# A hybrid encoder step on eight cores: later chains in the written orders, constants in the order of their use, and weighted sums three score tiles behind

## The chip, the cores and the metric

One Trainium2 chip, all 8 cores, one launch. Each core runs the same program on its own data, without talking to the others. The metric is device time in microseconds, of the slowest core. An engine is TensorE (PE), VectorE (DVE), ScalarE (ACT), GpSimd (POOL) or SyncE (SP); SP and POOL issue the DMAs.

## The reference

One layer of a streaming encoder on 4 prompt streams of 4096 frames and 32 running streams of 32 frames with 2048 cached frames each. Cut to what matters:

```python
h = rmsnorm(x, g_mix)
qa, ka, va, qr, kr, vr, g_ret, gate_a, gate_r = split(h @ w_in)          # 8 heads
qa, ka = rmsnorm per head half;  qr, kr = rotary(qr, kr)
o_a = softmax(q1 k1) v - lam * softmax(q2 k2) v      # two maps, chunk-causal; running streams also see the cache
o_a = rmsnorm(o_a, g_sub) * (1 - lam_init)
o_r = rmsnorm(retention(qr, kr, vr), g_rn) * silu(g_ret)                  # chunk recurrence with decay
x = x + (sigmoid(gate_a) * o_a + sigmoid(gate_r) * o_r) @ w_o
x = x + SwiGLU(rmsnorm(x));  x = x + sigmoid(rmsnorm(x) @ w_ple_gate) * (p @ w_ple)
```

The new keys, values and retention states are outputs too.

## The kernel before, in words

A prompt stream is shared by two cores. Each core has 17 own blocks of 128 tokens: 16 prompt blocks, and one that holds 4 running streams of 32 frames. For keys and values of the same stream it also projects the 16 "other" blocks of its partner. `attention_phase` runs over 8 heads of 17 steps (u = 17 h + t); `output_phase` (output projection, SwiGLU, the last gate) follows and is not touched.

**TensorE's order** is written out ahead by `tensor_order()`. It interleaves two lists so that both advance at the same share of their matmul columns. The fill items of a step are the projections O, X and Y (four parts each, `project`, L618), the transposes of the normalised x in the first head (H, `turn_normed`, L628), the turns of keys, queries and merged blocks (T, TM), and the retention (R, MS). The attention items are, for each score tile, S (`scores`, L705; 128 queries by 256 keys, both maps) and V (`weigh`, L733, the weighted sum). Tile P belongs to the prompt; C is a half (1024 frames) of a running stream's cache (L713 and L740, with L716 for the stream's own keys). `attention_items()` (L94) puts V of tile k behind S of tile k + AHEAD. Score tiles have three PSUM banks in turn (two in the first head, `banks_of_scores`), so S of tile n + 3 waits for the exponential of tile n, as V of tile n does. The exponentials lie in a ring of four tiles, PT.

**The other engines' orders** come from `follow_order()` (L185). Each piece of work that follows a TensorE item (table FOLLOW, L174) is placed at that item's end plus a lag in units of US = 2200 columns, and everything is sorted. Each engine then works strictly in this order. The names that matter here:

- exponential of a score tile: ACT, L825 (`weights`), 0.1 units behind S.
- X: D1 (DVE, squares and sums of queries and keys, L936, L939), N (ACT, `scales`, L841 and L845, the reciprocal roots), D2 (DVE, `normalise`, L945 and L951), KO (POOL, the keys to be stored). D3 (DVE, `rotate`, L957) and SW (POOL, `swing`, L1153) are the rotary and read cosT and sinT.
- Y: L1 (ACT, L851), LS (POOL, `gate_sum`, L1189), L2 (ACT, `gate_values`, L856), G (DVE and POOL, gates), SG (POOL, the swish with grns).
- V of a block's last tile: E (DVE, `block_end`, L1054 to L1072), EN (ACT, `block_scale`, L862 and L865), MX (DVE, `block_merge`, L1081 and L1089). A merged block is turned (L639) no earlier than 8.0 units after V.
- K0 (DVE, `constants`, L912 on): lambda and the scaled gains. POOL's whole order stands behind a wait for it, and so does L1 of ScalarE.
- first head: SQ (ACT, L783), HB (DVE, `normalise_x`, L901), HE (evictions of hT).

**The last head's cache.** `load_cache(n)` (L1141, POOL) fills one of two buffers (KcT and Vc) with half n as soon as the weighted sum of half n - 2 is done. `attention_tiles()` decides where the C tiles stand: `put_halves` puts them at block ends, from a due count of prompt tiles (the eighth head: 90 + 6 c for half c).

**The start.** SP issues the loads of x, then all constants, then the outputs and x blocks of the steps; x blocks sit in five buffers (NX), so x5 on can only be asked for when x0 on is normalised.

The lines that set the orders before, word for word:

```python
AHEAD = 2
HALF_FIRST, HALF_STEP, HALF_STEP_LAST = 90, 13, 6
...
for name, lag in FOLLOW.get(kind, ()):
    if len(key) < 3 or name == "E" or item[3] == 7:
        order.append((end + lag * US, (name,) + (key if name == "E" else key[:2])))
order.append((5.0 * US, ("K0",)))
order.sort(key=lambda x: x[0])
```

Of the kernel before, what the change touches and what calls it, by code (L numbers as in the profile page):

```python
# [14 lines left out]
NH = 8  # L15
# [6 lines left out]
NOWN = 17  # L22
# [10 lines left out]
WX, WO_, WY = 0, 320, 512  # L33
AHEAD = 2
US = 2200
LEAD = 8
HALF_FIRST, HALF_STEP, HALF_STEP_LAST = 90, 13, 6

# [33 lines left out]
def attention_tiles():  # L72


    tiles, n = [], 0
    halves = [(136 * h + HALF_FIRST + (HALF_STEP if h < NH - 1 else HALF_STEP_LAST) * c, h, c) for h in range(NH) for c in range(8)]

# [40 lines left out]
def tensor_order():  # L118
# [48 lines left out]
    while merged:  # L167
# [6 lines left out]
FOLLOW = {"O": (("Oe", 0.1),),  # L174
          "X": (("Xe", 0.1), ("SW", 1.2), ("D1", 1.8), ("D3", 3.0), ("N", 3.6), ("D2", 4.6), ("KO", 5.2)),
          "Y": (("Ye", 0.1), ("VA", 1.2), ("L1", 1.2), ("LS", 2.2), ("L2", 4.0), ("G", 5.4), ("SG", 6.4)),
          "T": (("Te", 0.2),),
          "R": (("Re", 0.2), ("Rd", 0.2), ("SB", 0.8), ("RQ", 2.2), ("RN", 4.0)),
          "MS": (("Md", 0.2),),
          "V": (("E", 0.5), ("EN", 3.0), ("MX", 4.5)),  # L180
          "TM": (("TMe", 0.3),),
# [10 lines left out]
def follow_order():  # L192

    order = []
    for end, item in TENSOR:
# [9 lines left out]
        for name, lag in FOLLOW.get(kind, ()):  # L205
            if len(key) < 3 or name == "E" or item[3] == 7:
                order.append((end + lag * US, (name,) + (key if name == "E" else key[:2])))
    order.append((5.0 * US, ("K0",)))
    order.sort(key=lambda x: x[0])

    merge_at = [at for at, item in order if item[0] == "MX"]
    n, moved = 0, []
# [69 lines left out]
TURN_BANKS = (SCORE_BANKS[2], SUM_BANKS[1])  # L282
NX, NB = 5, 4
OWN_BY_SCALAR = 0
GA_RING, R_RING, Q_RING = 12, 11, 11
# [94 lines left out]
def attention_phase(st, nc, sem, sb, psum, ident, epsT, mixT, W, wo_in, w_o, ckT, cvp, sr, w_in, g_q, g_k, g_sub, g_rn, lam_q, lam_k, c_cos,  # L380
# [85 lines left out]
    xt_in = [sem("xt_in%d" % k) for k in range(NX)]  # L466
    scr_out = [slots("scr_own", HT_SLOTS), slots("scr_oth", HT_SLOTS)]
    mrow_in, tri_in, rot_set = sem("B_mrow_in"), sem("B_tri_in"), sem("B_rot_set")
    w_got, kc_in, vc_in, k_out, v_out = [slots(n, 2) for n in ("w_in", "kc_in", "vc_in", "k_out", "v_out")]
# [53 lines left out]
    with nc.Block() as block:  # L523
        def sync_engine(e):
            q = Need(e)
# [26 lines left out]
            e.dma_start(out=gvec, in_=bc_rows(g_mix.tensor, 0, D)).then_inc(gm_in, 16)  # L552
            for n in range(1, NX):
                load_x(n)
            def write_keys(u):
# [3 lines left out]

            for dst, src in [(cosT[:, :, :, :], c_cos), (sinT[:, :, :, :, :], c_sin), (dec[:, :, :], c_dec), (cat[:, :, :], c_cat),  # L560
                             (rdec[:, :, :], c_rdec), (chn[:, :, :], c_chn), (ov[:, :], c_ov), (smask[:, :], c_smask),
                             (gsubs[:, :], bc_rows(g_sub.tensor, 0, 128)), (grns[:, :], bc_rows(g_rn.tensor, 0, NH * 128)),
                             (kf[:, 0, :], bc_rows(lam_q.tensor, 0, 128)), (kf[:, 1, :], bc_rows(lam_k.tensor, 0, 128))]:
                e.dma_start(out=dst, in_=src).then_inc(consts_in, 16)
            for j in range(3):
                e.dma_start(out=G[:, j, :], in_=bc_rows((g_k if j else g_q).tensor, 0, 64)).then_inc(consts_in, 16)
            load_x(NX)
# [3 lines left out]
            for u in range(NSTEP):  # L571
                h, t = divmod(u, NOWN)
                if u < NOWN:
                    load_x(2 * u + NX + 2)
                    store_hT(u + 1, 1)
                    load_x(2 * u + NX + 3)
                    store_hT(u + 1, 0)
                tok = slice(t * 128, (t + 1) * 128)
                if u:
# [190 lines left out]
        def scalar_engine(e):  # L770
# [45 lines left out]
            def weights(kind, h, i, g):  # L816
# [9 lines left out]
                elif g == 0:  # L826
                    e.activation(out=PT[:, n % 4, s:s + w], in_=bank(b, 0, w), func=AF.Exp, scale=0.125).then_inc(exp_done, 1)
                else:
                    q.wait_ge(consts_in, 16 * 15)
                    e.activation(out=PT[:, n % 4, s:s + w], in_=bank(b, 0, w), func=AF.Exp, scale=0.125,  # L830
                                 bias=smask[:, i // 2:i // 2 + 1]).then_inc(exp_done, 1)
# [58 lines left out]
        def vector_engine(e):  # L890
# [19 lines left out]
            def constants():  # L910
                q.wait_ge(consts_in, 16 * 15)
                e.tensor_tensor(out=An[:, :], in0=kf[:, 0, :], in1=kf[:, 1, :], op=ALU.mult).then_inc(lprod_done, 1)  # L912
# [42 lines left out]
            def rotate(h, t):  # L955
                u, n = 17 * h + t, 3 if t < SAMP else 2
                e.tensor_tensor(out=rt1[:, 0:n, :].rearrange("p j (a b) -> p j a b", a=2),  # L957
                                in0=bass.AP(z, (u % 2) * 960 + ZQ + 128, [[1920, 128], [192, n], [32, 2], [1, 32]]),
# [171 lines left out]
        def gpsimd_engine(e):  # L1130
# [18 lines left out]
            def swing(h, t):  # L1149
                u, n = 17 * h + t, 3 if t < SAMP else 2  # L1150
                q.wait_ge(proj_drained, fill_no("X", h, t) + 1)
                q.wait_ge(rot_done, u - 1)
                e.tensor_tensor(out=rt2[:, u % 2, 0:n, :].rearrange("p j (a b) -> p j a b", a=2),  # L1153
# [68 lines left out]

            e.dma_start(out=mrow[:, :], in_=c_mrow).then_inc(mrow_in, 16)
            e.dma_start(out=tri[:, :, :], in_=c_tri).then_inc(tri_in, 16)
            for k in range(0, 8, 2):
                load_weights(0, k)
            e.memset(V[:, :, :, 128:130], 1.0)
            e.memset(Vc[:, :, :, 128:130], 1.0)
# [620 lines left out]
```

## Time and profile before

| what | value |
|---|---|
| time, three runs | 2226.98 us median (2226.77 to 2228.98) |
| profiled execution, its own time | 2233.03 us |
| span of its slowest core (core 5) | 2231.5 us |
| spans of all cores | 2214.9 to 2231.5 us |
| mean granted TensorE clock | 0.984 to 0.987 on six cores, 0.972 and 0.973 on cores 4 and 5 |
| busy, core 5 | PE 2056.5, DVE 1461.1, ACT 1322.1, POOL 896.5 us |
| attention phase, core 5 | to about 1544 us; output phase behind it |

Views used: the page (busy time by engine), the stretches (busy time and granted clock by window), the waits (who waited for what, in total), the timeline (single instructions, with the idle time before each and what ended it), and the DMA issues. A time in a timeline row is the start in us from the start of the span, the second number its length; the bracket is the engine's idle time before it. In a row "A <- B", A is the instruction that waited and B the one that ended the wait. Line numbers are those of the kernel before; in the changed kernel ScalarE's and TensorE's lines lie 15 higher.

### The profile page before, as it was taken

The page shows a single profiled execution, that of the slowest core. Times are in us where ns is not written, and L with a number is a line of the kernel's source. Part 1 is how long each engine was busy: PE and PEld are TensorE (multiplying, and loading weights), DVE is VectorE, ACT ScalarE, POOL GpSimd, SP SyncE. Part 2 cuts the span into 40 slices and gives each one's busy share as a digit, 9 for nine tenths or more (in the row PEclk, how much of TensorE's full clock was granted, in tenths as well). Part 3 has the DMA queues.
Part 4 walks back from the last instruction along what each step waited for, and adds up shares of the span by engine and source line. Part 5 has one row for each costly group of instructions (what it writes and reads, how often), then busy time and mean ns, then how long its engine had stood idle before and what let it go on. Part 6 is the DMA issues. An engine that isn't in the chain of part 4 may idle for free. (4 is left out here: it accounts for less than half of the span.)

```text
span 2231.5 us, 59583 instructions; the slowest of 8 cores (2214.9 to 2231.5 us)
## 1 busy us (share of the span) xinstructions
PE 2056.5 (92%) x16682; PEld 1286.6 (58%) x16682; DVE 1461.1 (65%) x3999; ACT 1322.1 (59%) x3118; POOL 896.5 (40%) x1757
## 2 busy tenths in 40 slices
PE   2878999999999999999999999896999999999998
PEld 1456766666666666666666667564444555555444
DVE  3978787678768777877877876852434444444464
ACT  3878877777776877876777777784531111111164
POOL 2834655555555554555555555532000000000036
PEclk9999999999999999999999999998878999999999
DMA  8743764366355365356446447426813123322023
GB/s 229 208 124 98 131 120 87 87 113 107 75 119 96 84 118 107 84 113 105 90 101 117 86 96 123 83 37 101 186 46 52 25 29 43 43 34 34 1 58 122
DMA packets 203103, 206.99 MB, mean 93 GB/s; under 512 B 80416, under 2 KB 141216, under 8 KB 202656
## 3 DMA queue, kind: packets, MB, share of 16 engines
q0 software_dynamic: 111360, 73.61, 26.9%
q1 hardware_dynamic: 91424, 129.58, 19.5%
q8 instruction: 145, 2.38, 0.4%
q14 instruction: 174, 1.43, 0.2%
HBM read 240.03 MB, written 36.70 MB: 124 GB/s over the span
## 5 line engine op out<-in xcount | busy, mean ns | idle before, releaser
L618 PE MATMUL psum<-W,hT 128*128 128x512 bf16 (+1 forms) x3200 | 906.1, 373 | 17.9 <-DMA W<-w_in 13.6
L825 ACT ACTIVATE PT<-psum 128x512 bf16<-128x512 f32 x1088 | 624.9, 601 | 83.9 <-PE psum L705 76.5
L733 PE MATMUL psum<-V,PT 128*128 128x129 bf16 x4352 | 428.3, 221 | 64.6 <-ACT PT L825 52.4
L733 PEld LDWEIGHTS psum<-V,PT 128*128 128x128 bf16 x4352 | 322.4, 98 | 251.1 <-issue 111.7
L705 PE MATMUL psum<-QTz,KT 128*128 128x256 bf16 x2176 | 418.6, 274 | 6.8 <-ACT PT L825 6.6
L618 PEld LDWEIGHTS psum<-W,hT 128*128 128x128 bf16 x3200 | 278.7, 98 | 73.0 <-issue 22.0
L1628 ACT ACTIVATE sgC<-psum 128x436 bf16<-128x436 f32 (+1 forms) x110 | 58.7, 533 | 409.2 <-PE psum L1539 409.2
L705 PEld LDWEIGHTS psum<-QTz,KT 128*128 128x128 bf16 x2176 | 191.1, 98 | 144.5 <-issue 13.6
L1689 DVE TENSOR_TENSOR x<-psum,x 128x1024 f32<-128x1024 f32 x136 | 166.4, 1224 | 100.9 <-PE psum L1553 99.7
L1539 PE MATMUL psum<-mixT,Wu 128*128 128x436 bf16 (+1 forms) x880 | 186.3, 356 | 2.0 <-DVE actT L1682 2.0
L1539 PE MATMUL psum<-mixT,Wg 128*128 128x436 bf16 (+1 forms) x880 | 187.4, 358 | 0.0
L1553 PE MATMUL psum<-Wd,actT 128*128 128x512 bf16 x748 | 181.9, 381 | 4.6 <-DVE x L1689 4.6
L1682 DVE TENSOR_TENSOR actT<-psum,sgC 128x436 bf16<-128x436 f32 (+1 forms) x110 | 67.1, 610 | 166.7 <-PE psum L1539 166.2
L1173 POOL CAST V<-z 128x128 bf16<-128x128 f32 x128 | 42.7, 334 | 316.7 <-ACT Eg L814 316.6
L1469 POOL DMA_DIRECT2D Wg<-w_g x11 | 9.9, 901 | 342.6 <-PE psum L1539 327.2
L1153 POOL TENSOR_TENSOR rt<-z,sinT 128x192 f32<-128x192 f32 (+1 forms) x136 | 87.4, 643 | 127.6 <-ACT Eg L810 91.7
L1539 PEld LDWEIGHTS psum<-mixT,Wg 128*128 128x128 bf16 x880 | 88.0, 100 | 87.1 <-issue 6.0
L1539 PEld LDWEIGHTS psum<-mixT,Wu 128*128 128x128 bf16 x880 | 87.8, 100 | 82.5 <-issue 2.9
L1553 PEld LDWEIGHTS psum<-Wd,actT 128*128 128x128 bf16 x748 | 72.5, 98 | 87.8 <-issue 9.4
L1161 POOL TENSOR_TENSOR kf<-kn,G 128x128 f32<-128x128 f32 x136 | 73.4, 540 | 82.2 <-DVE kn L945 77.6
L1201 POOL TENSOR_TENSOR sg<-sa,grns 128x128 f32<-128x128 f32 x136 | 64.7, 476 | 68.7 <-DVE sa L973 65.5
L945 DVE TENSOR_TENSOR kn<-z,rs 128x384 f32<-128x384 f32 (+1 forms) x136 | 75.4, 554 | 23.7 <-ACT rs L845 23.4
(160 smaller groups left out, 3704.0 us busy)
## 6 DMA issues: line engine op xcount, KB each, us to landing
hT<-hT_scr SPq DMA_DIRECT2D x231, 256.0 KB, 3.4
W<-w_in POOLq DMA_DIRECT2D x32, 512.0 KB, 7.4
KcT<-ckT POOLq DMA_DIRECT2D x64, 256.0 KB, 6.0
Vc<-cvp POOLq DMA_DIRECT2D x64, 256.0 KB, 7.4
mixT<-x_own SPq DMA_DIRECT2D x17, 512.0 KB, 4.5
v_own<-zy SPq DMA_DIRECT2D x136, 64.0 KB, 2.6
k_own<-kf SPq DMA_DIRECT2D x136, 64.0 KB, 2.3
xtc<-x_own SPq DMA_DIRECT2D x17, 512.0 KB, 8.1
```

Of the source, the lines that this page charges most:

```text
L618: mm = e.matmul(bank(b, 0, w), lhsT=hT[:, u % HT_SLOTS, 1 if kind == "O" else 0, kt, :], rhs=W[:, h % 2, kt, c0:c0 + w], start=(kt == 0), ...
L705: mm = e.matmul(bank(b, k * 256, (k + 1) * 256), lhsT=KT[:, h % 2, 2 * g + k, :], rhs=queries, start=(k == 1 or g < i), stop=True, skip_gr ...
L733: mm = e.matmul(bank(ob, m * 129, (m + 1) * 129), lhsT=PT[:, n % 4, k * 256 + m * 128:k * 256 + (m + 1) * 128], rhs=V[:, h % 2, 2 * g + k, ...
L825: e.activation(out=PT[:, n % 4, 0:w], in_=bank(b, 0, w), func=AF.Exp, scale=0.125).then_inc(exp_done, 1)
L945: e.tensor_tensor(out=kn[:, 0:n, :].rearrange("p j (c d) -> p j c d", c=2), in0=bass.AP(z, (u % 2) * 960 + ZQ, [[1920, 128], [192, n], [64 ...
L1153: e.tensor_tensor(out=rt2[:, u % 2, 0:n, :].rearrange("p j (a b) -> p j a b", a=2), in0=bass.AP(z, (u % 2) * 960 + ZQ + 160, [[1920, 128], ...
L1161: e.tensor_tensor(out=kf[:, u % 2, :], in0=kn[:, 1, :], in1=G[:, 1:3, :].rearrange("p c d -> p (c d)"), op=ALU.mult).then_inc(kf_done, 1)
L1201: e.tensor_tensor(out=sg[:, u % 4, :], in0=sa[:, u % 2, :], in1=grns[:, h * 128:(h + 1) * 128], op=ALU.mult).then_inc(sg_done, 1)
L1539: mm = e.matmul(banks(ring, k, 0, c1 - c0), lhsT=w[:, slab % 2, kt, (f % 2) * 128:(f % 2 + 1) * 128], rhs=hT2[:, kt, c0:c1], start=(kt == ...
L1553: mm = e.matmul(banks("P", k, n * 512, (n + 1) * 512), lhsT=actT[:, g % 2, fl, b * 128:(b + 1) * 128], rhs=Wd[:, g % 2, fl, n * 512:(n + 1 ...
L1682: e.tensor_tensor(out=actT[:, g % 2, fl, c0:c1], in0=banks("U", k, 0, c1 - c0), in1=sg[:, n % 2, 0:c1 - c0], op=ALU.mult).then_inc(drained ...
L1689: e.tensor_tensor(out=x1[:, b, :], in0=banks("P", k), in1=x1[:, b, :], op=ALU.add).then_inc(drained["P"][k % 2], 1)
```

## The change

Four edits. The weighted sum stands three score tiles behind its scores. The chains behind X, Y and V are later in the orders: N, D2, KO, L2, G, SG, EN and MX by 0.6 to 1.0 units. The last head's cache halves stand in pairs, 15 prompt tiles apart. At the start SP asks for the 13 small constants right after x1, for the first four steps' rows of the rotary tables after x2, and for the rest (the tables' other 13 steps and grns of the heads 1 to 7, 2.4 MB) in the second step; K0 stands far earlier in DVE's order; POOL asks for the weights ahead of tri and mrow.

```diff
-AHEAD = 2
+AHEAD = 3
-HALF_FIRST, HALF_STEP, HALF_STEP_LAST = 90, 13, 6
+HALF_FIRST, HALF_STEP, HALF_PAIR = 90, 13, 15
-    halves = [(136 * h + HALF_FIRST + (HALF_STEP if h < NH - 1 else HALF_STEP_LAST) * c, h, c) for h in range(NH) for c in range(8)]
+    halves = [(136 * h + HALF_FIRST + (HALF_STEP * c if h < NH - 1 else HALF_PAIR * (c // 2)), h, c) for h in range(NH) for c in range(8)]
 FOLLOW = {"O": (("Oe", 0.1),),
-          "X": (("Xe", 0.1), ("SW", 1.2), ("D1", 1.8), ("D3", 3.0), ("N", 3.6), ("D2", 4.6), ("KO", 5.2)),
-          "Y": (("Ye", 0.1), ("VA", 1.2), ("L1", 1.2), ("LS", 2.2), ("L2", 4.0), ("G", 5.4), ("SG", 6.4)),
+          "X": (("Xe", 0.1), ("SW", 1.2), ("D1", 1.8), ("D3", 3.0), ("N", 4.6), ("D2", 5.4), ("KO", 6.0)),
+          "Y": (("Ye", 0.1), ("VA", 1.2), ("L1", 1.2), ("LS", 2.2), ("L2", 4.6), ("G", 6.2), ("SG", 7.2)),
-          "V": (("E", 0.5), ("EN", 3.0), ("MX", 4.5)),
+          "V": (("E", 0.5), ("EN", 4.0), ("MX", 5.5)),
-    order.append((5.0 * US, ("K0",)))
+    order.append((-1.2 * US, ("K0",)))
...
-            for n in range(1, NX):
-                load_x(n)
+            load_x(1)
+            for dst, src in [(kf[:, 0, :], bc_rows(lam_q.tensor, 0, 128)), (kf[:, 1, :], bc_rows(lam_k.tensor, 0, 128)),
+                             (dec[:, :, :], c_dec), (cat[:, :, :], c_cat), (rdec[:, :, :], c_rdec), (chn[:, :, :], c_chn),
+                             (ov[:, :], c_ov), (smask[:, :], c_smask), (gsubs[:, :], bc_rows(g_sub.tensor, 0, 128)),
+                             (grns[:, 0:128], bc_rows(g_rn.tensor, 0, 128))]:
+                e.dma_start(out=dst, in_=src).then_inc(consts_in, 16)
+            for j in range(3):
+                e.dma_start(out=G[:, j, :], in_=bc_rows((g_k if j else g_q).tensor, 0, 64)).then_inc(consts_in, 16)
+            def load_tables(t0, t1):
+                e.dma_start(out=cosT[:, t0:t1, :, :], in_=c_cos[:, t0:t1, :, :]).then_inc(tab_in, 16)
+                e.dma_start(out=sinT[:, t0:t1, :, :, :], in_=c_sin[:, t0:t1, :, :, :]).then_inc(tab_in, 16)
+            load_x(2)
+            load_tables(0, TAB)
+            load_x(3)
+            load_x(4)
...
+                if u == 1:
+                    load_tables(TAB, NOWN)
+                    e.dma_start(out=grns[:, 128:], in_=bc_rows(g_rn.tensor, 128, (NH - 1) * 128)).then_inc(tab_in, 16)
...
             def rotate(h, t):
                 u, n = 17 * h + t, 3 if t < SAMP else 2
+                q.wait_ge(tab_in, 16 * (2 if u < TAB else 5))
...
-            e.dma_start(out=mrow[:, :], in_=c_mrow).then_inc(mrow_in, 16)
-            e.dma_start(out=tri[:, :, :], in_=c_tri).then_inc(tri_in, 16)
             for k in range(0, 8, 2):
                 load_weights(0, k)
+            e.dma_start(out=tri[:, :, :], in_=c_tri).then_inc(tri_in, 16)
+            e.dma_start(out=mrow[:, :], in_=c_mrow).then_inc(mrow_in, 16)
```

`swing` (POOL) gets the same wait for the tables as `rotate`, and the two waits for the constants count 13 loads, not 15.

**SP at the start.** Before, behind x0, ident, g_mix and four more x blocks (xt lies in mixT):

```order
L542 DMA mixT<-x_oth 128x1024
L564 DMA cosT<-c_cos 128x1632
L564 DMA sinT<-c_sin 128x3264
L564 DMA dec<-c_dec 128x56
L564 DMA cat<-c_cat 128x16
```

Changed, the rows around x2, the third of the x blocks:

```order
L562 DMA G<-g_q 128x64
L562 DMA G<-g_k 128x64 x2
L544 DMA mixT<-x_oth 128x1024
L566 DMA cosT<-c_cos 128x384
L567 DMA sinT<-c_sin 128x768
L544 DMA mixT<-x_own 128x1024
L544 DMA mixT<-x_oth 128x1024
```

All small constants (of which G is the last) now stand ahead of x2, and four of the seventeen steps of the tables ahead of x3 and x4; before, whole tables and small constants stood behind x4.

**ScalarE in the middle of a head (fifth head, the step of the stall that the prediction looks at).** PT is an exponential, lnu and rsu are EN of a block, zy, z and the Eg that reads psum are evictions, Eg<-Eg,one is L1 and Eg<-Eg is L2. Before:

```order
L813 ACTIVATE zy<-psum 128x256
L814 ACTIVATE Eg<-psum 128x256
L825 ACTIVATE PT<-psum 128x512
L851 ACTIVATE Eg<-Eg,one 128x384
L862 ACTIVATE lnu<-ssu,el 128x1
L865 ACTIVATE rsu<-lnu 128x1
L807 ACTIVATE z<-psum 128x448
L825 ACTIVATE PT<-psum 128x512
L856 ACTIVATE Eg<-Eg 128x256
L825 ACTIVATE PT<-psum 128x512 x2
```

Changed:

```order
L866 ACTIVATE Eg<-Eg,one 128x384
L840 ACTIVATE PT<-psum 128x512
L822 ACTIVATE z<-psum 128x448
L840 ACTIVATE PT<-psum 128x512
L871 ACTIVATE Eg<-Eg 128x256
L877 ACTIVATE lnu<-ssu,el 128x1
L880 ACTIVATE rsu<-lnu 128x1
L840 ACTIVATE PT<-psum 128x512 x2
```

The block's lnu and rsu now stand behind one eviction, two exponentials and L2 that they stood ahead of or beside.

**TensorE in the last head, behind the fifteenth prompt block.** mrow and KT rows are prompt scores, KcT and Vc rows a cache half. Before:

```order
L713 MATMUL psum<-QTz,KcT 128x64 x8
L733 MATMUL psum<-V,PT 128x129 x4
L716 MATMUL psum<-QTz,KT 128x64
L733 MATMUL psum<-V,PT 128x129 x4
L713 MATMUL psum<-QTz,KcT 128x64 x8
L740 MATMUL psum<-Vc,PT 128x129 x16
L713 MATMUL psum<-QTz,KcT 128x64 x8
L740 MATMUL psum<-V,PT 128x129 x2
L716 MATMUL psum<-QTz,KT 128x64
L740 MATMUL psum<-Vc,PT 128x129 x16
```

Changed:

```order
L728 MATMUL psum<-QTz,KcT 128x64 x8
L748 MATMUL psum<-V,PT 128x129 x4
L728 MATMUL psum<-QTz,KcT 128x64 x8
L748 MATMUL psum<-V,PT 128x129 x4
L731 MATMUL psum<-QTz,KT 128x64
L748 MATMUL psum<-V,PT 128x129 x4
L720 MATMUL psum<-QTz,KT 128x256 x2
L755 MATMUL psum<-Vc,PT 128x129 x16
L720 MATMUL psum<-QTz,KT 128x256 x2
L755 MATMUL psum<-Vc,PT 128x129 x16
```

Three halves stood at this place, with only two buffers for them; now two stand here, as at each of the four places.

## Rows read from the trace of the kernel before

**Rows 1.** The page: busy time, share of the span and instructions, by engine, core 5.

```profile
PE 2056.5 (92%) x16682; PEld 1286.6 (58%) x16682; DVE 1461.1 (65%) x3999; ACT 1322.1 (59%) x3118; POOL 896.5 (40%) x1757
```

**Rows 2.** Stretch: length, busy PE, PEld, DVE, ACT, POOL, clock, DMA share, GB/s.

```profile
220.00:1440.00 1220.00, 1154.58 (x11063) 799.21 (x11061) 933.55 (x3079) 925.04 (x2275) 674.22 (x1440) 0.99 0.54 102
```

**Rows 3.** What engines waited for, 220 to 1440 us: total, times, longest.

```profile
ACT lns L841 <- DVE ss L939: 65.2, 56, 4.2
...
ACT lnu L862 <- DVE junkB L1072: 58.2, 60, 2.9
...
PE psum L733 <- ACT PT L825: 45.7, 51, 3.7
...
ACT Eg L856 <- POOL Eg L1189: 26.1, 29, 2.3
DVE kn L945 <- ACT rs L845: 22.8, 57, 1.0
```

**Rows 4.** Timeline of ScalarE, one stall of the fifth head: start, us, instruction, idle before.

```profile
859.49 0.29 ACT L862 ACTIVATE lnu<-ssu,el 128x1 f32<-128x1 f32 x1 [1.40 <-DVE junkB L1072]
```

**Rows 5.** Timeline of TensorE at the same place.

```profile
861.47 0.39 PE L733 MATMUL psum<-V,PT 128*128 128x129 bf16 x4 [1.31 <-ACT PT L825]
```

**Rows 6.** Timeline of TensorE in the fourth head, no stall.

```profile
612.82 0.38 PE L705 MATMUL psum<-QTz,KT 128*128 128x256 bf16 x2
613.04 0.59 PE L618 MATMUL psum<-W,hT 128*128 128x512 bf16 x2
613.47 0.39 PE L733 MATMUL psum<-V,PT 128*128 128x129 bf16 x4
```

**Rows 7.** What TensorE waited for, 112 to 220 us.

```profile
PE psum L705 <- ACT PT L825: 6.6, 8, 1.5
```

**Rows 8.** Busy time and granted clock after the longest stall, core 5.

```profile
680.00:690.00 10.00, 6.28 (x45) 3.87 (x44) 7.41 (x23) 6.42 (x17) 3.97 (x10) 0.83 0.95 169
```

**Rows 9.** Timeline of ScalarE, the start: the fifth x block arrives.

```profile
28.44 1.06 ACT L783 ACTIVATE mixT<-mixT 128x1024 bf16<-128x1024 f32 x1 [1.49 <-DMA mixT<-x_oth]
```

**Rows 10.** Timeline of VectorE, the start.

```profile
46.17 0.29 DVE L912 TENSOR_TENSOR An<-kf 128x128 f32<-128x128 f32 x1 [18.67 <-DMA G<-g_k]
...
47.96 1.28 DVE L901 SCALAR_TENSOR_TENSOR mixT<-mixT,KcT 128x1024 bf16<-128x1024 f32 x1
```

**Rows 11.** Timeline of TensorE, the start.

```profile
32.99 1.65 PE L618 MATMUL psum<-W,hT 128*128 128x448 bf16 x4 [13.62 <-DMA W<-w_in]
...
49.39 1.01 PE L628 MATMUL psum<-ident,mixT 128*128 128x128 bf16 x8 [8.36 <-DVE mixT L901]
```

**Rows 12.** Timeline of GpSimd, the start.

```profile
47.27 0.59 POOL L1153 TENSOR_TENSOR rt<-z,sinT 128x192 f32<-128x192 f32 x1 [35.15 <-DVE gsubs L916]
```

**Rows 13.** DMA issues from 0 to 60 us: count, KB each, us to landing.

```profile
sinT<-c_sin SPq DMA_DIRECT2D x1, 1632.0 KB, 28.1
```

**Rows 14.** Timeline of the SP queue: an x block is asked for.

```profile
58.49 0.38 SPq L542 DMA_DIRECT2D mixT<-x_own  x1
```

**Rows 15.** Timeline of ScalarE: the same block is first read.

```profile
72.02 1.07 ACT L783 ACTIVATE mixT<-mixT 128x1024 bf16<-128x1024 f32 x1
```

**Rows 16.** Timeline of GpSimd, last head: the load of a cache half.

```profile
1504.35 0.55 POOL L1145 DMA_DIRECT2D KcT<-ckT  x1 [7.64 <-PE psum L740]
```

**Rows 17.** Timeline of TensorE, last head: the two waits for cached keys.

```profile
1514.19 0.39 PE L713 MATMUL psum<-QTz,KcT 128*128 128x64 bf16 x8 [1.23 <-DMA KcT<-ckT]
...
1523.08 0.59 PE L713 MATMUL psum<-QTz,KcT 128*128 128x64 bf16 x8 [5.64 <-DMA KcT<-ckT]
```

**Rows 18.** Busy time and granted clock around these waits, core 5.

```profile
1510.00:1518.00 8.00, 4.54 (x67) 3.51 (x65) 1.79 (x8) 3.71 (x8) 0.01 (x1) 0.94 0.66 74
1518.00:1526.00 8.00, 2.92 (x31) 2.83 (x32) 0.65 (x2) 0.80 (x2) 1.43 (x2) 0.50 0.58 68
```

**Rows 19.** Busy time and granted clock, first part of the output phase, core 5.

```profile
1560.00:1710.00 150.00, 145.18 (x692) 69.70 (x693) 65.91 (x64) 53.27 (x101) 3.59 (x5) 0.81 0.47 97
```

**Rows 20.** The same stretch on core 0.

```profile
1560.00:1710.00 150.00, 134.47 (x750) 67.40 (x749) 72.69 (x72) 53.44 (x101) 6.08 (x8) 0.99 0.52 101
```

More of the change, by code:

```diff
@@ L283 @@
 NX, NB = 5, 4
+TAB = 4
 OWN_BY_SCALAR = 0
@@ L467, in attention_phase @@
     scr_out = [slots("scr_own", HT_SLOTS), slots("scr_oth", HT_SLOTS)]
+    tab_in = sem("B_tab_in")
     mrow_in, tri_in, rot_set = sem("B_mrow_in"), sem("B_tri_in"), sem("B_rot_set")
@@ L558, in write_keys @@
                 e.dma_start(out=k_own[t * 128:(t + 1) * 128, h * 128:(h + 1) * 128], in_=kf[:, u % 2, :]).then_inc(k_out[u % 2], 16)
[L560 to L566, printed above, removed]
             load_x(NX)
@@ L828, in weights @@
                 else:
-                    q.wait_ge(consts_in, 16 * 15)
+                    q.wait_ge(consts_in, 16 * 13)
                     e.activation(out=PT[:, n % 4, s:s + w], in_=bank(b, 0, w), func=AF.Exp, scale=0.125,
@@ L910, in constants @@
             def constants():
-                q.wait_ge(consts_in, 16 * 15)
+                q.wait_ge(consts_in, 16 * 13)
                 e.tensor_tensor(out=An[:, :], in0=kf[:, 0, :], in1=kf[:, 1, :], op=ALU.mult).then_inc(lprod_done, 1)
@@ L1151, in swing @@
                 q.wait_ge(proj_drained, fill_no("X", h, t) + 1)
+                q.wait_ge(tab_in, 16 * (2 if u < TAB else 5))
                 q.wait_ge(rot_done, u - 1)
```

## The prediction

> **What bounds the kernel now.** First the page: TensorE is busy 92% of the span of 2231.5 us, no other engine over 65% [rows 1]. So time can only come out of TensorE's idle time or out of its clock. Next the busy time by stretch. In the body, 220 to 1440 us (heads 1 to 7, without the ends), TensorE works 1154.6 of 1220 us at a granted clock of 0.99 [rows 2]: 65.4 us are idle there. DVE and ACT are 77% and 76% busy, so no engine's sum of work sets the pace; it is waits.
>
> Third, what was waited for in the body [rows 3]. Of TensorE's 65.4 us, 45.7 us in 51 stalls (0.9 us each, longest 3.7) are a weighted sum that waits for an exponential of ACT. ACT itself stood still behind three of its own items: lns 65.2 us in 56 waits, lnu 58.2 in 60, the second Eg 26.1 in 29, all for inputs from DVE or POOL that were not there yet. It works in order, so an exponential whose scores are ready stands behind such a wait. One place shows it whole: ACT waits 1.40 us for a block's sum of squares before lnu at 859.49 [rows 4], and TensorE's weighted sum starts at 861.47 after 1.31 us of idling for an exponential queued behind it [rows 5].
>
> The start and the last head come last, from the timeline.
>
> **The change, part by part.** I make the sum against the profiled run's own 2233.03 us, which lies 6 us above the median of the three runs; the forecast is then moved down by 6.
>
> *The body.* The unit of the lags: two projection matmuls (1024 columns) take from 613.04 to 613.47, a score tile (512) from 612.82 to 613.04 [rows 6], 0.42 ns a column, so 2200 columns are 0.92 us. The items that ACT waited at move later by 1.0, 1.0 and 0.6 units: 0.92 us for lns and lnu, 0.55 us for the second Eg. If each wait shrinks by that and no more than its own size allows on average, 56 x 0.92 + 60 x 0.92 + 29 x 0.55 = 51.5 + 55.2 + 16.0 = 122.7 of 149.5 us go, 82%. TensorE's stalls that they cause would fall from 45.7 to 8.2 us.
> The weighted sum's later place gives less than a tile: S of tile n + 3 takes the score bank of tile n and so waits for the same exponential. What is gained is the distance from V's old place to that S: 0.22 us where V stands just ahead of S, 0.65 us with two projection matmuls between [rows 6]; over the order's columns 1152 on average, 0.48 us. If only this worked, it would take at most 51 x 0.48 = 24.5 us from 45.7. With both, about half of the 8.2 that are left goes too, 41.6 in all. I take the middle of 24.5 and 41.6, **-33 us**, because DVE and POOL, in whose lists the same lags change, can be late in new places.
> What can be late next: N moves by 1.0 unit but D2 behind it by 0.8 only, so DVE's kn, which already waits 22.8 us in 57 waits for rs [rows 3], waits up to 0.18 us longer each time, some 10 us. Queued behind it on DVE are E and the evictions of the turns, for which TensorE waits in its turn. DVE has 286 us free in the body [rows 2], so I charge less than half: **+4 us** (0 to +10). The merge comes 0.92 us later, but its turn is only due 8.0 units after V, against 5.5: 2.3 us are left. That is nothing.
>
> *The clock.* After the longest stall the clock was 0.83 for the ten microseconds of 680 to 690 [rows 8], 1.7 us at the most. A shorter stall should save a part: **-1 us** (0 to -1.7).
> Here a rule speaks against the change. The body is dense already, at 0.99 [rows 2], and would become denser, but in the output phase core 5 was granted 0.81 for 150 us in which TensorE was 97% busy [rows 19], while core 0, 90% busy, had 0.99 [rows 20]. The Trainium skill, page "TensorE: Matmul & The Clock Gate", Part 1, says to budget 1.95 GHz instead of 2.4 for dense matmuls kept up on all cores. By it the whole body would run at 0.81 and cost 0.22 us more for each of its 1220 us (worked out below), 271 us, so some 2457 us in all; the 0.99 of a body that is 95% busy does not agree. I charge nothing here, and keep the clock as a rival.
>
> *The first head, up to 220 us.* From 50 to 112 us DVE is the bound and loses no work. From 112 to 220 scores wait 6.6 us in 8 stalls for a bank [rows 7]; with two banks V's new place gives nothing, the later ACT items a part: **-2 us** (0 to -4).
>
> *The start.* TensorE begins its projections at 32.99, when the weights arrive (13.6 us of waiting, unchanged: POOL asks only 128 KB earlier), and then stands from 41.03 to 49.39 [rows 11] for the normalised x4. Yet x4 had been there since 28.44 [rows 9]. DVE normalised it only at 47.96, because K0 ahead of it waited 18.67 us for the last constant, until 46.17 [rows 10]; POOL's whole list started at 47.27, after 35.15 us of waiting for the same [rows 12]. The constants were late for standing behind the sine table, issued at 7.9 and landed 28.1 us later, at 36.0 [rows 13]. Now 406 KB of constants and 576 KB of tables stand ahead of x4. The 854 KB behind the sine table took from 36.0 to 46.2, 84 KB/us; 5584 KB in all of SP's queue had come by 36.0, 155 KB/us. So the constants cost 2.6 to 4.8 us, the tables 3.7 to 6.9, and x4 lands 6.3 to 11.7 us later, at 34.7 to 40.1. From its arrival to its transposes DVE and ACT need 3.4 us (an estimate from the blocks ahead of it), so TensorE goes on at 38 to 43.5, not 49.39, and 5.9 us to all of the 8.36 are gained. K0 now stands ahead of x2 and x3 on DVE, and should be done near 25 us; if it is late, it holds both. I take **-7 us** (-8.4 to -3).
> The rest of the tables, 2.4 MB, goes ahead of an x block that is asked for at 58.49 [rows 14] and first read at 72.02 [rows 15], 13.5 us. At 155 KB/us the rest takes 15 us. The block arrives late, or just so: **+1 us** (0 to +4).
>
> *The last head.* Of two loads the first was issued at 1504.35 [rows 16], and the second half's keys were there at 1514.19, 9.8 us later; TensorE waited 1.23 us there and 5.64 us at the next half, at 1523.08 [rows 17]. In the 16 us around it TensorE idled 8.5 us and had a clock of 0.50 in the second eight [rows 18], about 1.5 us more: 10 us lost. In pairs, the next two loads start when the pair's sums are done, and 14 to 16 prompt tiles of about 0.5 us lie between: 7 to 8 of 9.8 us are covered, three times. That costs 3 x 2.3 = 7 us: **-3 us** (-6 to +3).
>
> The sum: -33 + 4 - 1 - 2 - 7 + 1 - 3 = **-41 us**, so 2192 against 2233, and **2186 us** on the median's footing.
>
> **The rivals.** *The wait changes places.* S of tile n + 3 needs the exponential that V needed, so the stall may only be written against S; and DVE, held at kn, brings E and its sums of squares later, so that lnu moved by 0.92 us finds them late again. For it: DVE's 57 waits [rows 3] and a three-bank ring. Against it: DVE has a quarter of its time free. Then the body gives half of the 24.5 us, 12, the start 3 more: -15, 2212 us.
> *It does not do what it says.* V's place gives nothing, the lags move waits from ACT to DVE and back, and the tables (+4) and pairs (+3) eat the start: within 4 us of 2227. Against it: the items that move are just those at which ACT waited.
> *The clock pays.* Denser work draws 0.81, as core 5 got for 150 us of the output phase [rows 19], in part of the body. Each microsecond at 0.81 instead of 0.99 costs 0.99 / 0.81 - 1 = 0.22 us, so 41 / 0.22 = 185 us at that clock, a sixth of the body, take the gain away, and the kernel is slower from there on. With 300 us: +67 - 41, 2253 us. For it: cores 4 and 5, which end last, are the ones with the lower clock. Against it: 0.99 at 95% busy [rows 2], and 0.99 on core 0 [rows 20].
>
> **How the numbers follow.** Chances: the forecast 0.68, the changed wait 0.18, no effect 0.06, the clock 0.08. The forecast's own range comes from its terms: all at their good ends -41.6 - 1.7 - 4 - 8.4 - 6 = -62, 2165 us; a body at 24.5 and +4 at the tables, 2198. The range 2162 to 2213 takes in the first rival, and leaves out some 0.2: the other two and tails. A measurement of this kernel can tell 0.2%, 4.5 us, from no change; the runs before differ by 2.2. Faster: forecast and first rival, 0.86. Same 0.06, slower 0.08.
>
> **What would show it.** In the changed profile: ACT's waits at lns, lnu and the second Eg in the body down from 149.5 to below 50 us in all; TensorE's waits for an exponential, at V and S together, from 45.7 to 10 to 20 us, TensorE at 1185 or more of 1220 us in the body; K0 done before 30 us and the fifth block's transposes at 38 to 44 us; in the last head three waits of about 2 us for cached keys, none of 5. Wrong, if the ACT waits stay and only DVE's grow, if the stalls stand at S with their old sum, or if the body's clock falls below 0.95.

## The result, and the profile after

The change takes 2178.23 us (median of four runs, 2176.10 to 2180.06) against 2227.82 us before: a ratio of 0.9777, 95% interval 0.9760 to 0.9794, or 49.6 us less. The forecast was 41 us less, 2186, in a range of 2162 to 2213. The sum is near, but it is made of a body that gave more than forecast and a start that gave next to nothing. Some executions of several kernels in the experiments, of the kernel before too, had half or all of the chip at a lower granted clock and took 2330 to 2500 us; the times and ratios given here leave these out.

The page of the change, core 5 again (busy time, share of the span, instructions), to be held against [rows 1]:

```profile
PE 2016.2 (93%) x16682; PEld 1280.3 (59%) x16682; DVE 1462.2 (67%) x3999; ACT 1322.5 (61%) x3118; POOL 912.9 (42%) x1757
```

The counts of instructions are the same; TensorE is 40 us less busy with the same matmuls, of which a part is the clock of this core's output phase (below).

To see where the time went, each core's span is cut at four rows of the timeline: the second eviction of Y (ScalarE's Eg<-psum 128x256, L814 before, L829 after) of the first, the seventeenth and the last step of the attention phase, and the first matmul of the output phase. On the page core of the change, core 5, the first three are these rows (start, length, instruction):

```profile
57.04 0.38 ACT L829 ACTIVATE Eg<-psum 128x256 f32<-128x256 f32 x1
...
237.89 0.38 ACT L829 ACTIVATE Eg<-psum 128x256 f32<-128x256 f32 x1
...
1437.08 0.38 ACT L829 ACTIVATE Eg<-psum 128x256 f32<-128x256 f32 x1
```

Worked out so for all eight cores of each profiled run, in the mean (us):

| kernel | start | first head | body | last head's end | output |
|---|---|---|---|---|---|
| before | 50.8 | 181.2 | 1242.5 | 71.4 | 676.6 |
| the change | 49.9 | 181.6 | 1199.5 | 65.8 | 674.3 |
| e1 lags only | 50.1 | 184.9 | 1199.0 | 72.7 | 676.1 |
| e2 AHEAD and pairs | 51.1 | 180.4 | 1223.4 | 66.8 | 673.4 |
| e3 old start | 51.0 | 183.2 | 1200.8 | 66.5 | 672.0 |
| e4 pairs only | 50.6 | 183.0 | 1242.4 | 64.5 | 672.9 |
| e5 x first | 44.6 | 181.3 | 1199.6 | 65.3 | 676.0 |
| e6 AHEAD = 2 | 50.3 | 184.9 | 1198.0 | 66.7 | 674.8 |
| e7 merge's lags | 50.9 | 179.9 | 1234.1 | 71.6 | 671.9 |
| e8 norms' lags | 51.2 | 182.9 | 1215.6 | 70.7 | 680.0 |
| e10 x first, K0 later | 45.3 | 182.3 | 1199.1 | 66.1 | 674.1 |
| e11 D2 later | 50.3 | 181.1 | 1198.6 | 65.0 | 674.7 |
| e12 lags twice | 49.6 | 196.5 | 1217.4 | 68.7 | 673.6 |
| e13 x first, D2 later | 44.7 | 181.9 | 1198.8 | 66.0 | 673.7 |

The body is the sharpest of these: before, all eight cores lie within 1242.1 and 1243.6. The start is the bluntest: its cores lie between 46.9 and 53.5 before, 44.1 and 57.0 after. The output phase is some 12 us longer on a pair of cores that were granted 0.81 for a part of it, as cores 4 and 5 in the profile of before [rows 19]; such a stretch came and went between runs of one kernel and is not the change's.

**The body gave 43 us.** Its two windows, the same steps before and after (length, busy PE, PEld, DVE, ACT, POOL, clock, DMA share, GB/s). Before:

```profile
229.45:1471.66 1242.21, 1174.40 (x11255) 812.85 (x11253) 951.45 (x3144) 940.79 (x2317) 685.57 (x1463) 0.99 0.53 100
```

After:

```profile
237.89:1437.08 1199.19, 1161.31 (x11248) 815.66 (x11246) 943.20 (x3139) 939.81 (x2315) 700.38 (x1463) 1.00 0.54 104
```

TensorE's idle time fell from 67.8 to 37.9 us (length less busy), 29.9 us, and its busy time by 13.1 us for the same matmuls but a few records. In ten-microsecond windows the clock cost 6.8 us before and 1.7 after (the sum of length times what is missing to 1.00), so 5 of the 13 are the clock; the window after the longest stall of before [rows 8] has no counterpart any more. The other 8 us I can't resolve.

What waited in the body after (the waits, 238 to 1437 us: total, times, longest), to be held against [rows 3]:

```profile
DVE kn L960 <- ACT rs L860: 47.8, 47, 2.0
ACT lnu L877 <- DVE junkB L1088: 17.6, 24, 1.8
ACT lns L856 <- DVE ss L954: 16.0, 20, 1.8
PE psum L664 <- DVE orb L1036: 11.0, 12, 1.9
ACT Eg L871 <- POOL Eg L1206: 9.7, 11, 2.4
PE psum L664 <- DVE knb L966: 5.9, 5, 2.6
PE psum L748 <- DVE oa L1070: 4.7, 4, 1.5
PE psum L654 <- DVE mixb L1105: 4.2, 9, 1.0
...
PE psum L717 <- ACT PT L840: 1.9, 4, 0.6
```

ScalarE's three waits are down from 149.5 to 43.3 us. The 45.7 us of weighted sums that waited for an exponential are gone, and 1.9 us at the scores' mask (L717) is all that is left in these rows. In their place TensorE waits for VectorE: 11.0 for orb, 5.9 for knb, 4.7 for oa, 4.2 for mixb. VectorE itself stands 47.8 us at kn, twice as long as before.

**The start gave next to nothing.** SP, ScalarE, VectorE and TensorE of core 5, from their timelines. SP:

```profile
9.81 12.28 SPq L560 DMA_DIRECT2D grns<-g_rn  x1
...
24.28 0.55 SPq L544 DMA_DIRECT2D mixT<-x_oth  x1
```

ScalarE, the first read of that block (its squares, SQ), then that of x3, and the eviction of a turned block:

```profile
40.99 1.06 ACT L798 ACTIVATE mixT<-mixT 128x1024 bf16<-128x1024 f32 x1 [18.02 <-DMA mixT<-x_oth]
...
44.84 1.06 ACT L798 ACTIVATE mixT<-mixT 128x1024 bf16<-128x1024 f32 x1 [1.92 <-DMA mixT<-x_own]
...
46.58 1.01 ACT L809 ACTIVATE hT<-psum 128x1024 bf16<-128x1024 bf16 x1
```

VectorE, K0:

```profile
39.86 0.29 DVE L927 TENSOR_TENSOR An<-kf 128x128 f32<-128x128 f32 x1 [15.44 <-DMA G<-g_k]
```

TensorE, the second block's transposes, its first projection and the fifth block's transposes:

```profile
24.57 1.01 PE L643 MATMUL psum<-ident,mixT 128*128 128x128 bf16 x8 [5.40 <-DVE mixT L916]
47.73 1.65 PE L633 MATMUL psum<-W,hT 128*128 128x448 bf16 x4 [22.15 <-ACT hT L809]
...
57.05 0.61 PE L643 MATMUL psum<-ident,mixT 128*128 128x128 bf16 x8
```

SP stood 12.28 us in the issue of the tenth small constant, and asked for x2 at 24.28. ScalarE could read that block at 40.99 and x3 at 44.84. The first projection needs only the first two blocks, which TensorE had turned by 25.6; but ScalarE's eviction of one of them stands, in the written order, behind the squares of x2 and x3, and came at 46.58. So TensorE began to project at 47.73, not at 32.99 [rows 11]. On core 7 the same issue held SP for 7.85 us and the first projection began at 36.13. So core 5 lost 7.6 us at the first step, core 7 gained 9.4, and the mean of all cores moved by -0.9.

**The last head's end** gave 5.6 us in the mean. The waits from 1437 to 1503 us have 2.8 us for cached keys, in place of 1.23 and 5.64 at two tiles [rows 17]:

```profile
PE psum L728 <- DMA KcT<-ckT: 2.8, 2, 1.5
```

### The profile page after: what moved, and what is told of

Its sections match the earlier page's. It is cut to its first block and busy times, and to the rows that moved or that the text cites. A ratio compares the mean times of both kernels' runs of the same rounds, so it can differ in the third digit from the quotient of the medians.

```text
span 2177.0 us, 59592 instructions; the slowest of 8 cores (2165.8 to 2177.0 us)
## 1 busy us (share of the span) xinstructions
PE 2016.2 (93%) x16682; PEld 1280.3 (59%) x16682; DVE 1462.2 (67%) x3999; ACT 1322.5 (61%) x3118; POOL 912.9 (42%) x1757
## 5 line engine op out<-in xcount | busy, mean ns | idle before, releaser
L748 PEld LDWEIGHTS psum<-V,PT 128*128 128x128 bf16 x4352 | 329.4, 98 | 171.4 <-issue 24.2
L1570 PE MATMUL psum<-Wd,actT 128*128 128x512 bf16 x748 | 181.6, 381 | 4.3 <-DVE x L1706 4.3
L1556 PE MATMUL psum<-mixT,Wu 128*128 128x436 bf16 (+1 forms) x880 | 180.6, 348 | 3.4 <-DVE actT L1699 3.4
L1556 PE MATMUL psum<-mixT,Wg 128*128 128x436 bf16 (+1 forms) x880 | 180.6, 348 | 0.0
L1178 POOL TENSOR_TENSOR kf<-kn,G 128x128 f32<-128x128 f32 x136 | 89.3, 657 | 87.3 <-DVE kn L960 85.8
```

The source lines that it names most:

```text
L748: mm = e.matmul(bank(ob, m * 129, (m + 1) * 129), lhsT=PT[:, n % 4, k * 256 + m * 128:k * 256 + (m + 1) * 128], rhs=V[:, h % 2, 2 * g + k, ...
L1178: e.tensor_tensor(out=kf[:, u % 2, :], in0=kn[:, 1, :], in1=G[:, 1:3, :].rearrange("p c d -> p (c d)"), op=ALU.mult).then_inc(kf_done, 1)
L1556: mm = e.matmul(banks(ring, k, 0, c1 - c0), lhsT=w[:, slab % 2, kt, (f % 2) * 128:(f % 2 + 1) * 128], rhs=hT2[:, kt, c0:c1], start=(kt == ...
L1570: mm = e.matmul(banks("P", k, n * 512, (n + 1) * 512), lhsT=actT[:, g % 2, fl, b * 128:(b + 1) * 128], rhs=Wd[:, g % 2, fl, n * 512:(n + 1 ...
```

## The experiments

**e1: the lags alone.**

```diff
-          "X": (... ("N", 3.6), ("D2", 4.6), ("KO", 5.2)),
+          "X": (... ("N", 4.6), ("D2", 5.4), ("KO", 6.0)),
-          "Y": (... ("L2", 4.0), ("G", 5.4), ("SG", 6.4)),
+          "Y": (... ("L2", 4.6), ("G", 6.2), ("SG", 7.2)),
-          "V": (("E", 0.5), ("EN", 3.0), ("MX", 4.5)),
+          "V": (("E", 0.5), ("EN", 4.0), ("MX", 5.5)),
```

> The kernel before with the new lags of N, D2, KO, L2, G, SG, EN and MX and nothing else. Theory: the lags carry the body, since they take away ScalarE's waits that the exponentials stood behind (149.5 us in the body before); TensorE's 45.7 us of waits at the weighted sum fall to 10 to 20 us and the time by 25 to 38 us, to 2190 to 2203. Rival: a weighted sum that stands two tiles behind keeps most stalls, and only AHEAD = 3 ends them: the time falls by under 12 us.

Measured: 2187.8 to 2198.8 us, ratio 0.9855 (0.9821 to 0.9889), and a body of 1199.0 us: 43.5 us less than before, all that the whole change gives there. The waits in the body:

```profile
DVE kn L945 <- ACT rs L845: 53.6, 49, 2.1
...
ACT lnu L862 <- DVE junkB L1072: 23.0, 24, 2.4
...
ACT lns L841 <- DVE ss L939: 15.9, 17, 2.5
ACT Eg L856 <- POOL Eg L1189: 11.3, 16, 2.0
PE psum L733 <- ACT PT L825: 11.1, 15, 1.8
PE psum L649 <- DVE orb L1020: 9.6, 9, 2.1
```

The theory holds, with ScalarE's waits at 50.2 us and TensorE's at 11.1. The first head paid 3.7 us.

**e2: AHEAD = 3 and the pairs alone.**

```diff
-AHEAD = 2
+AHEAD = 3
-HALF_FIRST, HALF_STEP, HALF_STEP_LAST = 90, 13, 6
+HALF_FIRST, HALF_STEP, HALF_PAIR = 90, 13, 15
```

> The kernel before with AHEAD = 3 and the cache halves in pairs (three halves at one place can't stand with V three tiles behind: the third needs a buffer that only V of the first frees, and that V would stand behind it). Theory: V's place is worth at most 0.48 us a stall, so ScalarE's waits stay near 149.5 us in the body and TensorE's wait falls from 45.7 to 20 to 30 us, a part of it now at S; with 3 to 8 us from the last head the time falls by 15 to 30 us. Rival: V's place is what the body needed: TensorE's wait under 10 us and the time 40 us or more below.

Measured: 2201.1 to 2213.1 us, ratio 0.9907 (0.9871 to 0.9942), about 21 us less; the body 1223.4, 19.1 us less. The waits in the body:

```profile
ACT lns L841 <- DVE ss L939: 65.8, 59, 3.0
ACT lnu L862 <- DVE junkB L1072: 57.0, 59, 2.6
...
ACT Eg L856 <- POOL Eg L1189: 29.0, 37, 2.3
...
PE psum L705 <- ACT PT L825: 19.7, 29, 2.4
...
PE psum L705 <- ACT PT L827: 5.4, 5, 1.7
```

As expected: ScalarE waits as it did, and TensorE's wait stands at S (L705) now, 25.1 us of it, not 45.7 at V. Alone, AHEAD = 3 is worth 19 us; behind the lags, nothing: 43.5 with the lags alone against 43.1 with both.

**e3: the change with the old start.**

```diff
-    order.append((-1.2 * US, ("K0",)))
+    order.append((5.0 * US, ("K0",)))
...
+            for n in range(1, NX):
+                load_x(n)
+            for dst, src in [(cosT[:, :, :, :], c_cos), (sinT[:, :, :, :, :], c_sin), (dec[:, :, :], c_dec), (cat[:, :, :], c_cat),
...
```

> The kernel before with lags, AHEAD = 3 and pairs, and its own start (the change without the new order of the constants and without K0 earlier). Theory: the new start costs what the profile of the change shows at the first eviction of Y, 57.0 against 49.4 us, 7.6 us, and nothing gives it back, so this kernel is 6 to 10 us faster than the change, 2168 to 2172. Rival: the first head's other bounds absorb the late start, and the time is within 3 us of the change.

Measured: 2179.1 to 2183.3 us, ratio 0.9799 (0.9775 to 0.9823), no faster than the change. The theory fell, and not for the rival's reason: the 7.6 us of core 5 were that core's, and in the mean of the cores the first step ends at 51.0 with the old start and 49.9 with the new. Reading one core's start as the kernel's was the mistake. In the first head this kernel is 1.6 us slower than the change, and on every core (182.8 to 183.4 against 180.7 to 182.4), so the new start is worth that little there.

**e4: the pairs alone.** HALF_PAIR as in e2, AHEAD = 2.

> The kernel before with the cache halves of the last head in pairs, and nothing else. Theory: the pairs alone bring the last head (from the last eviction of Y to the first matmul of the output phase) from 71.4 to 66 or 67 us, as in all kernels that have them; body and start as before. Rival: AHEAD = 3, which came with the pairs in those kernels, covers the loads, and with two tiles the last head stays at 70 us or more.

Measured: 2220.09 us, one run; the last head's end 64.5 us (64.0 to 65.1 on the eight cores) against 71.4, the body unchanged at 1242.4. The pairs alone do it, and 6.9 us is more than the 3 forecast.

**e5: x first, then the constants.**

```diff
-    order.append((-1.2 * US, ("K0",)))
+    order.append((5.0 * US, ("K0",)))
-            load_x(1)
+            for n in range(1, NX):
+                load_x(n)
...
-            load_x(2)
             load_tables(0, TAB)
-            load_x(3)
-            load_x(4)
```

> The changed kernel with x1 to x4 ahead of the 13 small constants and of the tables' first four steps, and K0 at its old place in VectorE's order; the rest of the tables is still asked for in the second step. Theory: the new start lost because the small constants held up the SP queue and the x blocks behind them; with x first, the first projection starts near 33 us as before and the fifth block's transposes come at 38 to 44 us, 5 to 11 us before those of the kernel before: 12 to 18 us faster than the change, 2160 to 2166. Rival: the small loads slow the weights and the later x blocks wherever they stand, and the time is that of e3 or worse.

Measured: 2170.4 to 2177.2 us, ratio 0.9760 (0.9740 to 0.9781). The first step's eviction comes at 44.6 us in the mean, 5.3 before the change's; the slowest core's seventeenth step at 231.4, not 237.9. That is 6, not 12 to 18: I had again reckoned from core 5. Cores 0, 2, 5 and 6 are near 41, the others at 46 to 49. Where it was late, K0 was: VectorE of core 1,

```profile
42.76 0.29 DVE L925 TENSOR_TENSOR An<-kf 128x128 f32<-128x128 f32 x1 [11.15 <-DMA G<-g_k]
```

and of core 5:

```profile
36.19 0.29 DVE L925 TENSOR_TENSOR An<-kf 128x128 f32<-128x128 f32 x1 [4.07 <-DMA G<-g_k]
```

That K0 and the step came late together does not show that K0 held it; e10 tests that.

**e10: e5 with K0 behind the normalising of x4.** K0 at 6.0 units.

> The kernel with x1 to x4 ahead of the constants (e5) and K0 behind the normalising of x4 in VectorE's order. Theory: in e5 the first eviction of Y came at 40 to 42 us on some cores and at 46 to 49 on others, and on core 1 VectorE stood at K0 for the last constant until 42.76 with x4 already there; behind x4, K0 holds nobody on TensorE's way, so the eviction comes at 40 to 44 us on all cores and the slowest core's first step ends 3 to 6 us earlier: 2164 to 2169. Rival: the rotary, which waits for the tables, and GpSimd, whose list stands behind K0, are needed 3 us later anyway, and the seventeenth step ends no earlier than in e5 (226 us in the mean of the cores).

Measured: 2173.2 to 2176.0 us, ratio 0.9758 (0.9725 to 0.9790); first step 45.3 in the mean, on three cores still at 48 to 50, and the seventeenth at 227.6, not 225.9. The rival's reading: K0's place in VectorE's order isn't what makes these cores late. The timelines of core 1 show what does, the sixth x block, x5: ScalarE waited 7.78 us for it, the first step's eviction stands behind its squares in ScalarE's order, and TensorE waited 7.11 us for that eviction. ScalarE:

```profile
46.19 1.06 ACT L796 ACTIVATE mixT<-mixT 128x1024 bf16<-128x1024 f32 x1 [7.78 <-DMA mixT<-x_own]
...
48.28 0.37 ACT L827 ACTIVATE Eg<-psum 128x256 f32<-128x256 f32 x1
```

TensorE:

```profile
48.80 3.57 PE L631 MATMUL psum<-W,hT 128*128 128x512 bf16 x8 [7.11 <-ACT Eg L827]
```

On core 4 the squares came at 38.80 and the eviction at 40.89; on every core of e5 and e10 it follows them by 2.0 to 2.1 us. It did so in the kernel before too, on core 5:

```profile
47.41 1.06 ACT L783 ACTIVATE mixT<-mixT 128x1024 bf16<-128x1024 f32 x1 [0.26 <-DMA mixT<-x_own]
...
49.41 0.38 ACT L814 ACTIVATE Eg<-psum 128x256 f32<-128x256 f32 x1
```

SP asks for x5 behind the constants and the tables, in e10 at 31.73 on core 1 and at 27.41 on core 4; the 13 constants alone took its queue 22.5 and 20.8 us there, so behind the first five blocks they hold up the sixth. Why the cores differ stays open.

**e6: the change with AHEAD = 2.**

> The changed kernel with AHEAD = 2 again, all else as changed. Theory, formed after the first runs: with the lags, V's place is worth nothing more in the body (the lags alone gave 43.5 us there, all together 43.1), so the body stays at 1198 to 1202 us from the first to the last step's eviction of Y and the time within 5 us of the change; about 11 us of waits at V for an exponential come back, and as much goes from TensorE's waits for orb and knb. Rival: V's place is worth what it gave alone, 19 us in the body, and the time rises to 2190 or more.

Measured: 2179.6 to 2182.0 us, ratio 0.9794 (0.9777 to 0.9812); the body 1198.0. The theory holds: 10.4 us of waits at V return and the waits for orb and knb fall from 16.9 to 13.3:

```profile
PE psum L748 <- ACT PT L840: 10.4, 14, 1.9
PE psum L664 <- DVE orb L1036: 9.5, 9, 2.1
...
PE psum L664 <- DVE knb L966: 3.8, 3, 1.7
```

The other waits fell by less than 10.4, so this exchange doesn't add up to the body's 1.5 us in waits alone. What AHEAD = 3 does give is in the first head: 181.6 against 184.9, with no overlap between the cores of the two kernels (180.7 to 182.4, 183.6 to 186.0). How it does so is not settled.

**e7: the lags of EN and MX alone.**

> The kernel before with the later lags of EN and MX only (ScalarE's lnu and rsu, VectorE's merge). Theory: ScalarE's waits at lnu go (58 us of 149 in the body before), those at lns and the second Eg stay, so TensorE keeps the stalls behind these: 12 to 22 us of the body's 43 are gained. Rival: one of the three waits causes nearly all stalls; if it is lnu, 35 us or more are gained here, if not, under 8.

Measured: 2215.74 us, one run; the body 1234.1, 8.4 us less. lnu's wait is gone, lns took over and TensorE kept most of its wait:

```profile
ACT lns L841 <- DVE ss L939: 75.0, 47, 3.9
PE psum L733 <- ACT PT L825: 35.6, 43, 2.5
...
ACT lnu L862 <- DVE junkB L1072: 9.3, 16, 1.2
```

**e8: the lags of N, D2 and KO alone.**

> The kernel before with the later lags of N, D2 and KO only (ScalarE's lns and rs, VectorE's kn and knb). Theory: ScalarE's waits at lns go (65 us in the body before), those at lnu and the second Eg stay; 12 to 22 us of the body's 43 are gained, and the first head, where VectorE is the bound, pays 2 to 4 us. Rival: as for the merge's lags: 35 us or more if lns causes nearly all stalls, under 8 if it causes few.

Measured: the body 1212.1 us on the six cores that kept their clock, 30.4 us less. Both expectations of even shares fell: the norms' lags carry 70% of the 43, the merge's 19%, and, if the parts add up, some 4.7 us are left for the gates' (43.5 less 8.4 and 30.4; that piece was not run). N, D2 and KO moved together here, so which of the three carries the 30 us is not shown. The waits of core 0:

```profile
ACT lnu L862 <- DVE junkB L1072: 75.1, 65, 2.5
...
DVE kn L945 <- ACT rs L845: 50.9, 43, 2.1
PE psum L733 <- ACT PT L825: 25.5, 31, 1.9
...
ACT lns L841 <- DVE ss L939: 7.2, 12, 1.6
```

It isn't the size of a wait on ScalarE that tells what it costs: lns and lnu were 65 and 58 us before.

**e11: D2 and KO later again** (6.0 and 6.6).

> The changed kernel with D2 at 6.0 units and KO at 6.6 (5.4 and 6.0 in the change). Theory: what is left of TensorE's idle time in the body (some 38 of 1199 us) comes from VectorE, which waits 48 us at kn for rs and brings orb, oa and mixb late; with D2 later that wait falls below 25 us and the body by 4 to 10 us. Rival: knb is then late for the turn of the next step, TensorE's waits for knb grow from 6 us to over 10, and the body stays or grows.

Measured: 2177.88 us, one run; the body 1198.6, 0.9 us less. kn waits 30.6 us, not 47.8, and knb makes TensorE wait 12.0, not 5.9. The rival's exchange, at no gain and no loss clear of the spread between cores.

**e12: the lags moved once more.**

> The changed kernel with the lags moved once more by the same amounts (N 5.6, D2 6.2, KO 6.8, L2 5.2, G 7.0, SG 8.0, EN 5.0, MX 6.5). Theory: ScalarE's three waits (43 us left in the body) go below 20 us, but TensorE waits for exponentials no more, so the body gains at most 3 us, and late knb and mixb (the merge is 1.5 units ahead of its turn) take it back: body 1197 to 1206 us. Rival: ScalarE's order still sets the pace, and the body falls by 8 us or more.

Measured: 2215.13 us, one run; the body 1217.4, 18 us more, and the first head 196.5, 15 us more. Both expectations missed. ScalarE's waits are all but gone (lns 4.5, lnu 3.3). Now VectorE waits 54.8 us for TensorE's retention (L689; 2.8 us in the change), and TensorE 18.4 and 17.8 us for VectorE's mixb and knb:

```profile
DVE S L1020 <- PE psum L689: 54.8, 39, 2.6
...
PE psum L654 <- DVE mixb L1105: 18.4, 16, 2.9
PE psum L664 <- DVE knb L966: 17.8, 13, 2.4
```

Which of these waits makes the others is not shown. With e11: near the change's lags D2's place is flat, and one more step for all of them loses 33 us in the first head and the body.

**e13: e5 with e11's lags.**

> The changed kernel with x1 to x4 ahead of the constants and K0 at its old place (e5), and with D2 at 6.0 and KO at 6.6 units. Theory: the two edits touch different stretches and add up: the seventeenth step ends 5 to 6 us earlier than in the change in the mean of the cores, the body is as in the change within 1 us, so 2169 to 2175 us and a ratio of 0.974 to 0.977 against the kernel before. Rival: the slowest core's start, which differs by up to 13 us between cores, decides, and the time is that of the change, 2176 us or more.

Measured: 2170.5 to 2179.3 us, ratio 0.9739 (0.9707 to 0.9772); beside it the kernel before ran at 2225 to 2240. It is below the change (0.9760 to 0.9794), but the intervals overlap; that it beats the change is likely, not shown. It beats the kernel before.

## Why the prediction came out as it did, point by point

- **The body, -33 and the stalls behind it.** The mechanism was right: ScalarE's waits fell below 50 us as forecast, and the weighted sum's stalls with them, further than the 10 to 20 us that I had named (e1, e2). Its two causes were not to be added: I took the middle between the weighted sum's place alone, at most 24.5 us, and both, 41.6. The place alone gave 19.1, the lags alone 43.5, both 43.1.
- **Late in new places, +4.** TensorE's waits for orb, knb, oa and mixb grew from 3.6 + 1.8 + 1.7 and none for knb to 25.8 us; kn's wait for rs grew by 25 us, not 10. So 44 us of waits went (45.7 to 1.9) and 19 came; the idle time of the body fell by 29.9, near the 29 of -33 + 4, out of two terms that were both too small.
- **The clock, -1.** This term was mis-sized: the clock gave 5 us, and the busy time fell by 8 more that the sum has no term for. With the 29.9 us of idle time that is why the body gave 43 us and not 30.
- **The clock as a rival.** The changed body ran denser, 97% busy, at 1.00. The Trainium skill's rule ("TensorE: Matmul & The Clock Gate", Part 1, to budget 1.95 GHz for dense matmuls on all cores) does not agree with the body of the change. A granted clock of 0.81 did come in e8, on cores 6 and 7 alone. The two windows are of core 6 and core 0 of e8, the same 120 us:

```profile
237.00:357.00 120.00, 119.22 (x989) 80.42 (x987) 81.65 (x271) 82.59 (x202) 60.31 (x130) 0.81 0.55 105
```

```profile
237.00:357.00 120.00, 113.54 (x1105) 79.35 (x1104) 92.09 (x305) 90.84 (x226) 69.90 (x146) 1.00 0.61 115
```

  At 0.81 core 6 did 989 matmuls where core 0 did 1105: 10.5% less work, so 0.12 us for each microsecond of core 0's work (1105 / 989 - 1), half of the 0.22 that I had charged. One part of the difference is that the slower TensorE was idle for 0.8 us where core 0's was idle for 6.5; the other, that a matmul's busy time grew by 17% (119.22 / 989 against 113.54 / 1105) and not by 23%, is not explained here.
- **The first head, -2.** Measured +0.4; the lags alone cost 3.7 (e1), and AHEAD = 3, for which I charged nothing with two banks, gave 3.2 (e6). The new start gave 1.6 (e3).
- **The start, -7.** This step failed. I priced the 13 small loads by their bytes, 2.6 to 4.8 us, where before they ran behind large ones. Put first, they held the SP queue itself, 12.28 us in one issue, and with it x2 to x4; K0 was done at 43.6, not near 25. I had also left out what stands ahead of the evictions in ScalarE's order: the squares of x2 and x3 ahead of the one that the first projection needs, and those of x5 ahead of the first step's, so that in the kernel before K0 was not all that this step waited for (e10). The mean of the cores moved by 0.9 us. With the x blocks first (e5) it moves by 6.2, most of the forecast 7. K0 itself held x2's normalising by less than 1 us on core 5; it was x2 that came late.
- **The rest of the tables, +1.** No wait for them shows; on core 5 the rest of cosT was there 4.7 us after its issue.
- **The last head, -3.** Right in kind, mis-sized: 5.6 us in the change, 6.9 by the pairs alone.

The sum by the means of the cores: -0.9 + 0.4 - 43.1 - 5.6 - 2.4 for the output phase, -51.5 before rounding, against 49.6 between the medians. That the forecast of 41 came so near is in part luck: the body gave 13 us more than forecast and the last head 2.6 more, the start gave 6 less and the first head 2.4 less.

## What to carry to other kernels

When engines run written orders, a stall on one is often a wait that another engine took in order, ahead of the work that mattered: move the waiting item, not the item that stalls. The second remedy for the same stall was then worth nothing in the body here. How much such an item costs isn't read from its own waiting time; test the items one at a time, and past the optimum as well. At a start, count the loads and their place in the queue, not only their bytes; look for late loads that an engine's order puts ahead of unrelated evictions; and read it on all cores: one core's start differed from another's by 13 us in the same run.

## What was not expected of the hardware

Behind nine small loads SP stood in the issue of the tenth for 7.85 us on one core and 12.28 us on another, in one run of the same program. In e8 cores 6 and 7 were granted 0.81 from about 50 to 365 us, with short breaks, while core 0 had 0.94 to 1.00; in the 120 us shown it cost about 12%, not 23%.
